# More buffers for the residual and gate rows of the expert passes, and another order of three steps

**Profile.** The page is one execution under the profiler, slowest core; times in us unless marked ns, Lnnn a source line. Parts: engine busy times, 40 slices in busy tenths (PEclk is TensorE's granted clock), DMA queues, the critical chain, the costliest instruction groups (busy, mean ns, idle before and its releaser), DMA issues.

```text
span 5477.5 us, 78236 instructions; the slowest of 8 cores (5354.3 to 5477.5 us)
## 1 busy us (share of the span) xinstructions
PE 3220.2 (59%) x23017; PEld 1711.3 (31%) x23017; DVE 2032.3 (37%) x4983; ACT 1652.3 (30%) x2633; POOL 1624.5 (30%) x1376
## 2 busy tenths in 40 slices
PE   3668557775457773667754716455555445555555
PEld 0234334443334442344432402222222222222222
DVE  0236453554434543445544332222223222222323
ACT  0235544443534442444433401111111111111111
POOL 1213141222222221412211223343433333334343
PEclk7889788997778986789975958777777777777777
DMA  9434535434334445321112532342232344323210
GB/s 156 151 61 68 95 104 111 89 88 64 88 107 90 92 86 75 104 77 63 53 34 89 157 92 92 96 151 96 75 119 85 110 141 145 100 87 101 70 34 12
DMA packets 269006, 508.07 MB, mean 93 GB/s; under 512 B 136139, under 2 KB 153291, under 8 KB 251712
## 3 DMA queue, kind: packets, MB, share of 16 engines
q0 software_dynamic: 138240, 266.82, 20.5%
q1 hardware_dynamic: 130368, 236.23, 15.1%
HBM read 933.48 MB, written 168.76 MB: 201 GB/s over the span
## 4 chain that ended last, share of the span: by engine, by line
PE 29%; issue 16%; DVE 15%; another core or an unknown queue 14%; DMA 13%; ACT 6%; POOL 5%; DVEq 1%; SPq 1%; ACTq 0%; POOLq 0%
PE ps L682 6%; PE ps L757 4%; DMA B_wg<-wsc_g,B_widx 4%; PE ps L1380 3%; PE ps L714 2%; ACT A_pT L848 2%; PE ps L1350 2%; POOL A_h2f L1182 2%; DMA A_ot<-od 2%; PE ps L773 2%; PE ps L698 2%; PE ps L673 2%; PE ps L1357 2%; DVE B_tb L1531 1%
## 5 line engine op out<-in xcount | busy, mean ns | idle before, releaser
L1350 PE MATMUL ps<-B_wg,B_xT 128*128 128x512 bf16 x1392 | 467.1, 496 | 968.2 <-DMA B_wg<-wsc_g,B_widx 868.6
L848 ACT ACTIVATE A_pT<-ps 128x1024 bf16<-128x1024 f32 (+3 forms) x768 | 694.9, 914 | 560.7 <-PE ps L698 389.6
L1521 DVE SCALAR_TENSOR_TENSOR B_av<-ps,B_x2g,B_sg 128x512 bf16<-128x512 f32 x174 | 130.1, 748 | 1371.0 <-remote 844.8
L1413 ACT ACTIVATE B_sg<-ps 128x512 bf16<-128x512 f32 x174 | 103.9, 597 | 1659.8 <-PE ps L1350 1194.4
L1350 PEld LDWEIGHTS ps<-B_wg,B_xT 128*128 128x128 bf16 x1392 | 156.2, 117 | 1205.4 <-issue 1122.7
L682 PE MATMUL ps<-A_hT,A_wub 128*128 128x512 bf16 x1664 | 435.0, 408 | 155.4 <-DVE A_rt L1055 82.6
L714 PE MATMUL ps<-A_dv,A_pT 128*128 128x129 bf16 x4352 | 394.9, 235 | 111.1 <-DVE A_pT L1066 50.9
L1585 POOL DMA_INDIRECT B_x2g<-x2d,B_gidx x87 | 86.6, 996 | 1086.5 <-DVE B_yo L1554 1085.2
L1357 PE MATMUL ps<-B_wu,B_xT 128*128 128x512 bf16 x1392 | 373.8, 416 | 7.4 <-DMA B_wu<-wsc_u,B_widx 3.8
L714 PEld LDWEIGHTS ps<-A_dv,A_pT 128*128 128x128 bf16 x4352 | 303.7, 105 | 190.1 <-issue 137.7
L1380 PE MATMUL ps<-B_wd,B_aT 128*128 128x512 bf16 x1392 | 320.1, 384 | 27.2 <-DMA B_wd<-wsc_d,B_widx 20.5
(11 more groups left out here) (189 smaller groups left out, 5453.4 us busy)
## 6 DMA issues: line engine op xcount, KB each, us to landing
A_xs<-x SPq DMA_DIRECT2D x128, 512.0 KB, 4.4
x2d<-A_xs SPq DMA_DIRECT2D x64, 512.0 KB, 4.0
Ada_adst<-w_ada SPq DMA_DIRECT2D x12, 2048.0 KB, 9.4
A_wub<-wsc_in SPq DMA_DIRECT2D x32, 512.0 KB, 4.9
wsc_g<-w_exp POOLq DMA_DIRECT2D x16, 1024.0 KB
wsc_u<-w_exp POOLq DMA_DIRECT2D x16, 1024.0 KB
wsc_d<-w_exp POOLq DMA_DIRECT2D x16, 1024.0 KB
A_xs<-w_out SPq DMA_DIRECT2D x32, 512.0 KB, 4.5
```

The lines of the kernel that those rows point to most:

```text
L848: e.activation(out=dst, in_=src, func=AF.Exp, scale=0.125).then_inc(SEM["act_pr"], 1)
L1350: i_ = e.matmul(bank(x), lhsT=xT[p % 2][:, k, :], rhs=wg[x][:, k * 512:(k + 1) * 512], start=(k == 0), stop=(k == 7))
```

**Old kernel.**

| what | value |
|---|---|
| time, median of 3 | 5572.32 us (5468.63 to 5583.3) |
| the profiled execution: time, span | 5479.01 us, 5477.5 us (slowest core) |
| spans of the 8 cores | 5354.3 to 5477.5 us |
| mean granted TensorE clock, both dies | 0.799 and 0.795 |
| busy share PE, DVE, ACT, POOL | 59%, 37%, 30%, 30% |
| largest idle of TensorE before one line | 968.2 us, before the gate products, 868.6 us of it ended by the gate weights' DMA |

**Computes.**

```python
def reference(x, ...):
    ...                                   # adaLN, differential and sliding-window attention
    x = x + gt1 * mix
    h2 = rmsnorm(x, g_ffn[l]) * (1.0 + sc2) + sh2
    y = hierarchical_moe(h2, ...)         # D = 1024, 16 experts of width 512
    x = x + gt2 * y                       # gt2: one row of 1024 gates per sequence
    return rmsnorm(x, g_final)

def hierarchical_moe(h, ...):
    ...                                   # top-1 group of 4, then top-2 of its 4 experts
    for e in range(N_EXPERTS):
        a = jax.nn.silu(h @ w_gate[e]) * (h @ w_up[e])
        y = y + combine[..., e:e + 1] * (a @ w_down[e])
    return y
```

**Patch.** The residual rows get 8 buffers in place of 5, the gate rows 6 in place of 4, and the waits that guard them follow. GpSimd issues the store of pass p-3 ahead of the row fetches of pass p+3, between the weight fetches of the two sides, and no longer behind side 1. VectorE runs `final(p - 2)` between the two `act_mul` and no longer behind `gated(p - 1)`. ScalarE runs `square(p - 2)` ahead of the second `silu`.

```diff
-        x2g = [rB.alloc(f"x2g{i}", [128, XW], F32) for i in range(5)]
-        Gg = [rB.alloc(f"Gg{i}", [128, D], F32) for i in range(4)]
+        x2g = [rB.alloc(f"x2g{i}", [128, XW], F32) for i in range(8)]
+        Gg = [rB.alloc(f"Gg{i}", [128, D], F32) for i in range(6)]
...
@@ moe_act @@
+                if p >= 2:
+                    square(p - 2)
                 if p < NPASS:
                     silu(p, 1)
-                if p >= 2:
-                    square(p - 2)
...
@@ moe_dve @@
             for p in range(NPASS + 2):
                 if p < NPASS:
                     act_mul(p, 0)
+                if p >= 2:
+                    final(p - 2)
+                if p < NPASS:
                     act_mul(p, 1)
                 if 1 <= p <= NPASS:
                     gated(p - 1)
-                if p >= 2:
-                    final(p - 2)
...
@@ moe_pool @@
             def load_x2(p):
-                if p >= 5:
-                    e.wait_ge(SEM["m_yo"], p - 4)
+                if p >= 8:
+                    e.wait_ge(SEM["m_yo"], p - 7)
...
             def load_g(p):
-                if p >= 4:
-                    e.wait_ge(SEM["m_y"], 2 * (p - 3))
+                if p >= 6:
+                    e.wait_ge(SEM["m_y"], 2 * (p - 5))
...
                         next_weight(1, x, p + 1)
+                    if x == 0 and p >= 3:
+                        store(p - 3)
                     if x == 0 and p + 3 < NPASS:
                         load_h(p + 3)
                         load_x2(p + 3)
                         load_g(p + 3)
-                if p >= 3:
-                    store(p - 3)
                 if 1 <= p < NPASS:
                     e.wait_ge(SEM["m_dn"], 2 * p)
                     for x in range(2):
                         next_weight(2, x, p)
```

More of the change, by code:

```diff
@@ L1307, in build_nc @@
                "m_xtr", "m_xT", "m_g", "m_sg", "m_u", "m_av", "m_atr", "m_aT", "m_dn", "m_y", "m_z", "m_ss", "m_rs", "m_yo", "l_gfin")
-        signal(*[f"l_hg{i}" for i in range(4)], *[f"l_x2{i}" for i in range(5)], *[f"l_G{i}" for i in range(4)],
+        signal(*[f"l_hg{i}" for i in range(4)], *[f"l_x2{i}" for i in range(8)], *[f"l_G{i}" for i in range(6)],
                *[f"st_out{i}" for i in range(2)], *[f"l_w{w}{i}" for w in "gud" for i in range(2)], "l_wfirst0", "l_wfirst1")
@@ L1426, in square @@
                     e.wait_ge(SEM["m_ss"], p)
-                e.activation(out=junk3[:], in_=x2g[p % 5][:, 0:D], func=AF.Square, scale=1.0 / 32, accum_out=stat[:, 12 + p % 2:13 + p % 2]).then_inc(SEM["m_ss"], 1)
+                e.activation(out=junk3[:], in_=x2g[p % 8][:, 0:D], func=AF.Square, scale=1.0 / 32, accum_out=stat[:, 12 + p % 2:13 + p % 2]).then_inc(SEM["m_ss"], 1)
             after_mixing(e)
@@ L1517, in act_mul @@
                 e.wait_ge(SEM["m_sg"], n + 1)
-                e.wait_ge(SEM[f"l_x2{p % 5}"], 16 * (p // 5 + 1))
+                e.wait_ge(SEM[f"l_x2{p % 8}"], 16 * (p // 8 + 1))
                 if p >= 2:
                     e.wait_ge(SEM["m_atr"], p - 1)
-                e.scalar_tensor_tensor(out=av[p % 2][x][:], in0=bank(2 + x), scalar=x2g[p % 5][:, D + x:D + x + 1], in1=sg[x][:],
+                e.scalar_tensor_tensor(out=av[p % 2][x][:], in0=bank(2 + x), scalar=x2g[p % 8][:, D + x:D + x + 1], in1=sg[x][:],
                                        op0=ALU.mult, op1=ALU.mult).then_inc(SEM["m_av"], 1)
             def gated(p):
-                e.wait_ge(SEM[f"l_G{p % 4}"], 16 * (p // 4 + 1))
+                e.wait_ge(SEM[f"l_G{p % 6}"], 16 * (p // 6 + 1))
                 if p >= 1:
@@ L1530, in gated @@
                     e.wait_ge(SEM["m_dn"], 2 * p + half + 1)
-                    e.tensor_tensor(out=tb[:, hs], in0=bank(4 + half), in1=Gg[p % 4][:, hs], op=ALU.mult).then_inc(SEM["m_y"], 1)
+                    e.tensor_tensor(out=tb[:, hs], in0=bank(4 + half), in1=Gg[p % 6][:, hs], op=ALU.mult).then_inc(SEM["m_y"], 1)
                 e.wait_ge(SEM["m_y"], 2 * p + 2)
-                e.tensor_tensor(out=x2g[p % 5][:, 0:D], in0=tb[:], in1=x2g[p % 5][:, 0:D], op=ALU.add).then_inc(SEM["m_z"], 1)
+                e.tensor_tensor(out=x2g[p % 8][:, 0:D], in0=tb[:], in1=x2g[p % 8][:, 0:D], op=ALU.add).then_inc(SEM["m_z"], 1)
             def final(p):
@@ L1553, in final @@
                     e.wait_ge(SEM[f"st_out{p % 2}"], 16 * (p // 2))
-                e.scalar_tensor_tensor(out=yo[p % 2][:], in0=x2g[p % 5][:, 0:D], scalar=y, in1=gfin_bc[:], op0=ALU.mult, op1=ALU.mult).then_inc(SEM["m_yo"], 1)
+                e.scalar_tensor_tensor(out=yo[p % 2][:], in0=x2g[p % 8][:, 0:D], scalar=y, in1=gfin_bc[:], op0=ALU.mult, op1=ALU.mult).then_inc(SEM["m_yo"], 1)
             after_mixing(e)
@@ L1582, in load_x2 @@
             def load_x2(p):
-                if p >= 5:
-                    e.wait_ge(SEM["m_yo"], p - 4)
-                e.indirect_dma_start(out=x2g[p % 5][:], out_offset=None, in_=x2d, in_offset=bass.IndirectOffsetOnAxis(ap=gidx[:, p:p + 1], axis=0),
-                                     bounds_check=lim_tok, oob_is_err=False).then_inc(SEM[f"l_x2{p % 5}"], 16)
+                if p >= 8:
+                    e.wait_ge(SEM["m_yo"], p - 7)
+                e.indirect_dma_start(out=x2g[p % 8][:], out_offset=None, in_=x2d, in_offset=bass.IndirectOffsetOnAxis(ap=gidx[:, p:p + 1], axis=0),
+                                     bounds_check=lim_tok, oob_is_err=False).then_inc(SEM[f"l_x2{p % 8}"], 16)
             def load_g(p):
-                if p >= 4:
-                    e.wait_ge(SEM["m_y"], 2 * (p - 3))
-                e.indirect_dma_start(out=Gg[p % 4][:], out_offset=None, in_=gates,
-                                     in_offset=bass.IndirectOffsetOnAxis(ap=gsel[:, p:p + 1], axis=0)).then_inc(SEM[f"l_G{p % 4}"], 16)
+                if p >= 6:
+                    e.wait_ge(SEM["m_y"], 2 * (p - 5))
+                e.indirect_dma_start(out=Gg[p % 6][:], out_offset=None, in_=gates,
+                                     in_offset=bass.IndirectOffsetOnAxis(ap=gsel[:, p:p + 1], axis=0)).then_inc(SEM[f"l_G{p % 6}"], 16)
             def next_weight(w, x, p):
@@ L1607, in moe_pool @@
                 e.memset(hg[i][:], 0.0)
-            for i in range(5):
+            for i in range(8):
                 e.memset(x2g[i][:], 0.0)
```

**Forecast.** A loop through GpSimd's queue was taken to bound the expert passes; 9 us less over 87 passes, about 780 us, took the profiled 5479 us to 4700 and the median 5572 us to 4790; 4740 us taken, range 4570 to 4980 us.

**Effect.** The edit saved 10.8% of the run time.

The median went from 5520.48 us (4 runs) to 4889.77 us (4841.57 to 4970.71, 4 runs). That is 630 us less, inside the forecast range and 150 us above the forecast point. The ratio is 0.892, with a 95% interval of 0.879 to 0.904. Some executions are slower, in the longest of the four after (the next profile) with a lower granted clock on one die; a ratio with an interval leaves out that one and the two longest before, and between the others the gain is about 590 us (means of 5466.2 and 4873.7 us). The quotient of the medians is 0.886.

What follows compares the result with a forecast made beforehand.

Steps and rivals of the forecast that it cites:

- What bounds the passes: Expert passes, last 2270 us or so: a loop through GpSimd's queue, no engine's work; GpSimd's wait 1072.6 us over 81 passes.
- The moved store and final product keep GpSimd and VectorE from waiting: Expert passes: the moved steps keep both engines from waiting on the newest down product; no size of its own.
- What is left is ten GpSimd issues, 12.7 us: Each expert pass after the change: ten GpSimd issues of 1.00 us with 0.27 us between, 12.7 us.
- The average of 17 us a pass: Expert passes after the change: estimated 17 us on average, 9 us less than before, with passes that change an expert longer.
- floor of 13 us: Expert passes after the change: no pass gets under about 13 us.
- The forecast's 26.0 us a pass before: Expert passes before the change: 192 GpSimd issues in a 500 us window are 19.2 passes of 26.0 us.
- 780 us less: Whole expert stage: 9 us less a pass over 87 passes, about 780 us.
- 4740 us: Whole kernel: predicted time, taken between 4700 us and 4790 us; range 4570 to 4980 us.
- the 4790 us: Whole kernel: predicted median after the change, from a median of 5572 us before.
- Not slower: Whole kernel: chance 0.02 of slower by over 2%, 0.03 of within 2%, 0.95 of faster by over 2%.
- The strongest counter-case: Side 1's weights, behind store and three row fetches, land later than 5.7 us by the wait removed; about 5500 us; chance unstated.

**Why the prediction was right, and where it was off.**

"A pass" is here the time from the first gate product to the last down product of the expert stage, over its 87 passes. A core without stalls is one on which TensorE is idle only where the program makes it wait.

**What bounds the passes: right, and the main cause of the gain.** The forecast said that a loop through GpSimd's queue bounds them: the fetch of residual rows, issued in order ahead of side 1's gate weights, waits for the final product of an earlier pass, and that follows the newest down product. With eight residual and six gate buffers alone, and all steps where they were, the time fell to 0.890 of before, the same as with the whole change (0.892, 0.879 to 0.904). GpSimd's wait for the final product ahead of that fetch, 995.8 us on one core, was gone, and TensorE's pass went from 24.0 to 14.3 us there.

**The moved store and final product keep GpSimd and VectorE from waiting: true only without the buffers.** With the moved steps alone the kernel took 0.920 of before (0.912 to 0.928) and 17.0 us a pass, since the gate-row fetch still waited for the gate step (288.1 us on one core). With the buffers in, the moves bring nothing: 14.3 us a pass without them, 14.4 us with them. The forecast's sum took both as one and did not say which carried it.

**What is left is ten GpSimd issues, 12.7 us: the right bound.** On a core without stalls GpSimd is occupied 474 of 500 us. With one of its ten issues and the data behind it taken out, a pass fell by 1.4 us; with the issue left in and only its data gone, it fell by 0.4 us. A pass takes 14.4 us and not 12.7 us on average because an issue now lasts 1.10 us against 1.00 us before, 1 us a pass, and because GpSimd still waits some 0.8 us a pass.

**The average of 17 us a pass: too high for a core without stalls, by 2.6 us.** It added time for the passes that fetch new expert weights. These do take longer: on one such core the 19 passes in which GpSimd's transfers moved over 3.5 MB took 18.3 us on average, the 45 under 2.2 MB took 12.8 us. But they raise the average over the light passes by some 1.5 us only, where the forecast had allowed about 4 us above its floor of 13 us. The forecast's 26.0 us a pass before was too high as well: it came from one window of the slowest core, which took 25.1 us over the whole stage, and a core without stalls 24.0 us. Such a core thus gained 9.6 us a pass, where 9 us was forecast from two values that were both over.

**780 us less: this is the term that missed; about 590 us was measured.** The first medians differ by 630 us, but like compared with like it is about 590 us (5466.2 and 4873.7 us), and it was 589 us when both kernels were measured again (5467.64 and 4878.29 us). A core without stalls did gain more, from 5356.3 to 4512.7 us, 844 us. But the time is that of the slowest core. Its pass went from 25.1 to 18.1 us, 7.0 us less and not 9, and that is the miss: 2 us over 87 passes are 174 us. That 17 us was forecast and 18.1 us came out there is luck, for the sum had no term for what lengthens it. In the expert stage the slowest core took 326 us longer than the core without stalls. TensorE idled 203 us more on it, with 143 us of gaps at places where the program waits for nothing, and was busy 123 us more for the same matmuls, at a granted clock of 0.88 against 0.95. Before the change no core had such gaps, but for one of 3.1 us. The forecast carried the slowest core over as if its distance to the others would stay; it was 121 us before and 356 us after. What causes the gaps stays open.

**4740 us: nearer than its terms.** The growth of that distance, 235 us, made the number too low. The gain of the other cores, 844 us and not 780 us, took some 60 us of that back, and the middle between 4700 and 4790 us some 40 us more, since the 4790 us started from a median of 5572 us, where the kernel before took 5468 us when it was measured again. The 150 us that are left are thus a larger miss made smaller by two others, and no good estimate of the slowest core.

**Not slower: right.** The strongest counter-case, a landing of side 1's weights made later by the rows ahead of it in the queue, by as much as the wait removed, did not come. In one pass with the whole change they are issued at 3903.72 us and TensorE starts on them at 3912.24 us, 8.5 us against 5.7 us before, but they are issued so early that only 2.68 us of it is waited for.

**What to carry to other kernels.**

When one engine issues all transfers in program order, a wait for a free buffer at one transfer holds every transfer behind it. Look for the wait with the largest sum on the issuing engine, write down the loop that it closes, and see whether another buffer or another place in the program opens it; here either did most of the work and both together did no more than the first. After that the number of issues sets the pass, empty fetches included. And estimate the slowest core by itself: a gain on most cores is not the metric's gain when some cores are held by something else.

**What the runs showed of the hardware.**

**Stalls of TensorE inside a run of independent instructions.** Idle of TensorE over 0.7 us that the profile puts down to "issue" falls on pairs of cores: most on 0 and 1 and on 6 and 7 in one execution of the whole change (219 to 280 us a core), on 2 and 3 with the buffers alone (211 and 273 us), on 0 and 1 with the whole change again (220 and 218 us), and cores 4 and 5 had none in any profile of a changed kernel. Of the last, 130 and 143 us stand before matmuls that wait for nothing. With the moved steps alone, at 17 to 20 us a pass, this part is some 12 us at most on any core; before the change, at 24 us a pass, it is 3.1 us.

In one stall of core 6 TensorE has done three of eight transposes between which the program has no wait, does one more at 3939.48 us and one at 3943.43 us, and goes on at 3944.44 us. VectorE, ScalarE and GpSimd stood still until TensorE went on, because TensorE's signals came late too: the last matmuls of the down and the gate product start at 3931.85 and 3933.58 us, and the semaphore updates that they make are on record at 3944.56 and 3944.66 us.

**The slow cores are those whose record has holes.** In the seven profiles of changed kernels, cores with over 15 us of "issue" gaps have 24.6 to 28.1 thousand semaphore updates in the trace, all the others 34.2 to 37.4 thousand, for nearly the same work. Before the change the two slowest cores have 29.9 and 29.1 thousand and cores 0 to 3 have 37.1 to 37.4 thousand. So part of the "issue" idle can be a wait whose end was not recorded. Whether the recording slows these cores or whatever slows them also costs records, no run here tells.

What causes the stalls stays open. Fewer fetches went with smaller sums (134 and 109 us with the gate rows not fetched), but a fetch that moves nothing took as long as the full one in five of six executions. Instruction fetches do not tell the cores apart: 49 and 54 packets on the two instruction queues in the stage, none over 2.3 us, on core 1 with 111 "issue" gaps over 0.7 us as on core 5 with none. Another issuing engine for the rows was not tried.

**GpSimd's issues lengthen under two of VectorE's instructions.** Before, an issue took 1001 ns on average on core 5, and 28 of 857 overlapped any VectorE instruction. With the whole change it took 1099 ns. Of 858 issues, 310 overlapped the final product or the residual addition, both 128x1024 in f32 with two wide inputs in SBUF; 133 of these lasted over 1.06 us, up to 2.06 us. Of the 548 others none did, also not the 159 that overlapped the activation or the gate product, which read one wide input from PSUM. The Trainium skill, "SBUF — State Buffer", section "Who interferes with whom", says that a VectorE instruction with two inputs in SBUF contends with a GpSimd instruction that reads SBUF; an indirect DMA takes its indices from a tile in SBUF, and the trace agrees, with 85 us in all on core 5, counted above 1 us an issue.

**The granted clock did not matter on a core without stalls.** At 0.83 in the window of one core 5 and 0.94 in the window of the other, the pass took 14.5 and 14.4 us: the faster clock turned into idle of TensorE, since GpSimd set the pass. Whether it matters on a core with stalls, where TensorE was busy 1170 us at 0.88 against 1047 us at 0.95 on one without, was not separated.
